# A streaming-encoder block: the sum gates' weights loaded in four places, the first rows' residual add on GpSimd, v ahead of the last scores

**Trace summary.** The page is one execution under the profiler, slowest core; times in us unless marked ns, Lnnn a source line. Parts: engine busy times, 40 slices in busy tenths (PEclk is TensorE's granted clock), DMA queues, the critical chain, the costliest instruction groups (busy, mean ns, idle before and its releaser), DMA issues.

```text
span 625.4 us, 10630 instructions; the slowest of 8 cores (615.8 to 625.4 us)
## 1 busy us (share of the span) xinstructions
PE 554.4 (89%) x2853; PEld 251.2 (40%) x2910; DVE 368.8 (59%) x634; ACT 349.3 (56%) x587; POOL 166.0 (27%) x180
## 2 busy tenths in 40 slices
PE   2869789999999960999899969999999999999986
PEld 0324344444444420444344424444444444444442
DVE  0477997987687740566533324554556546556576
ACT  5478688778777870478625343434344434443464
POOL 2011531332455540223523321122121222121200
PEclk9979999999999995899899999999999999999999
DMA  8997600087333388000580585123422232221323
GB/s 167 201 173 188 158 19 10 9 111 133 84 78 77 78 125 153 8 10 10 84 128 1 101 169 64 45 78 85 102 84 69 62 75 67 85 68 51 118 85 117
DMA packets 38888, 55.19 MB, mean 88 GB/s; under 512 B 27440, under 2 KB 27824, under 8 KB 37296
## 3 DMA queue, kind: packets, MB, share of 16 engines
q1 hardware_dynamic: 35088, 37.05, 22.8%
q0 software_dynamic: 3744, 17.47, 18.5%
HBM read 57.29 MB, written 8.39 MB: 105 GB/s over the span
## 4 chain that ended last, share of the span: by engine, by line
PE 64%; DMA 14%; DVE 8%; issue 7%; ACT 5%; SPq 1%; POOL 0%; DVEq 0%; ACTq 0%; POOLq 0%
PE bank L1168 46%; PE bank L1199 12%; DMA ktB<-kT 5%; DMA xC<-x 2%; DMA xT<-xT 2%; DMA WAq<-w_A 2%; DVE hT L850 2%; DMA x1T<-x1b 2%; DVE cE L888 1%; DVE yo L1094 1%; PE bank L1230 1%; PE bank L1244 1%; SPq L267 1%; PE bank L1250 1%; PE bank L1216 1%
## 5 line engine op out<-in xcount | busy, mean ns | idle before, releaser
L402 POOL TENSOR_TENSOR ypT<-ta,tb 128x512 bf16<-128x512 f32 x32 | 40.5, 1266 | 135.9 <-DVE tb L1057 135.9
L1168 PE MATMUL bank<-hT,Wzb 128*128 128x512 bf16 x251 | 61.5, 387 | 4.4 <-DVE ta L1054 4.2
L1168 PE MATMUL bank<-hT,Wza 128*128 128x512 bf16 x251 | 59.9, 380 | 0.3
L363 POOL TENSOR_TENSOR U<-Gst,dec 128x512 bf16<-128x512 f32 (+1 forms) x30 | 25.7, 856 | 127.9 <-DVE Gst L947 111.7
L1168 PE MATMUL bank<-Wg,x1T 128*128 128x512 bf16 x250 | 57.2, 379 | 2.1 <-DMA x1T<-x1b 1.8
L1168 PE MATMUL bank<-Wout,ypT 128*128 128x512 bf16 x250 | 57.4, 379 | 0.5 <-issue 0.2
L1054 DVE TENSOR_TENSOR ta<-ta,bank 128x512 f32<-128x512 f32 x32 | 21.9, 685 | 57.2 <-PE bank L1168 57.2
L1168 PEld LDWEIGHTS bank<-hT,Wzb 128*128 128x128 bf16 x256 | 25.3, 99 | 35.5 <-issue 6.2
L931 DVE TENSOR_TENSOR smk<-bank,maskcs 128x512 bf16<-128x512 f32 x32 | 22.0, 686 | 27.4 <-PE bank L1231 27.4
L1168 PEld LDWEIGHTS bank<-Wg,x1T 128*128 128x128 bf16 x256 | 24.6, 98 | 32.3 <-issue 3.8
L925 DVE CAST vb<-bank 128x512 bf16<-128x512 f32 x32 | 22.0, 687 | 25.8 <-PE bank L1168 25.6
(11 more groups left out here) (146 smaller groups left out, 1131.4 us busy)
## 6 DMA issues: line engine op xcount, KB each, us to landing
xT<-xT SPq DMA_DIRECT2D x16, 512.0 KB, 8.1
xC<-x SPq DMA_DIRECT2D x16, 512.0 KB, 5.1
out<-yo SPq DMA_DIRECT2D x12, 512.0 KB, 3.4
stage<-w_ab SPq DMA_DIRECT2D x8, 512.0 KB, 6.2
Wza<-w_z POOLq DMA_DIRECT2D x2, 1024.0 KB, 17.3
Wzb<-w_z POOLq DMA_DIRECT2D x2, 1024.0 KB, 22.5
Wout<-w_out POOLq DMA_DIRECT2D x2, 1024.0 KB, 13.9
Wg<-w_g POOLq DMA_DIRECT2D x2, 1024.0 KB, 19.0
```

The lines of the kernel that those rows point to most:

```text
L363: pool.tensor_tensor(out=U[G % 2][:, 0:nb, :], in0=Gst[:, 0:nb, :], in1=dec[S % 2][:, 0:nb, tt:tt + 1].to_broadcast([128, nb, 128]), op=AL ...
L402: pool.tensor_tensor(out=ypT[s % 2][:, fb, :], in0=ta[n % 2], in1=tb[n % 2], op=ALU.add).then_inc(g_yp, 1)
L1168: ins = pe.matmul(out, lhsT=l, rhs=r, start=(i == 0), stop=(i == n - 1))
```

**Old kernel.**

| what | value |
|---|---|
| time, median of 3 | 627.78 us (627.66 to 629.04) |
| time of the profiled execution | 627.01 us |
| its span, slowest core (core 4) | 625.4 us; cores 615.8 to 625.4 us |
| TensorE matmuls busy | 554.4 us, 89% |
| VectorE, ScalarE, GpSimd busy | 368.8, 349.3, 166.0 us |
| chain that ended last | PE 64%, DMA 14%, DVE 8%, issue 7%, ACT 5% |
| DMA ktB<-kT in that chain | 5% |

**Computes.**

```python
h = rms_norm(x, norm_pre[i])
proj = h @ w_in[i]
qA, fA, iA, gA, qB, kB, vB, gB, aB, zA, zB = jnp.split(proj, split_points, axis=-1)
...
o_a = head_rms_norm(o_a, head_norm_a[i], H_A) * jax.nn.silu(gA)
log_alpha = jax.nn.log_sigmoid((aB @ w_gla_up[i] + b_gla[i]).astype(jnp.float32)) / GLA_TAU
o_b = gated_linear_attention_chunked(...)
o_b = head_rms_norm(o_b, head_norm_b[i], H_B) * jax.nn.silu(gB)

y = jax.nn.sigmoid(zA) * (o_a @ w_branch_a[i]) + jax.nn.sigmoid(zB) * (o_b @ w_branch_b[i])
y = y @ w_out[i]
x = x + rms_norm(y, norm_post[i])
e = rms_norm(p[i] @ w_ple[i], norm_ple[i])
x = x + jax.nn.sigmoid(x @ w_ple_gate[i]) * e
```

**Patch.**

- Each of pairs 8 to 11 begins with one quarter of the sum gates' weights: Wza's first half, Wzb's first half, Wza's second half, Wzb's second half. Pair 10 had all four.
- For row block 0 the residual add is one GpSimd instruction (`x1_rows`) in place of two on VectorE, and x1 is turned by TensorE and copied by ScalarE in place of a DMA transpose.
- In pairs 14 and 15 `v_rows` comes ahead of `scores`.
- The low-rank projection (WBa) waits for one output gate less; in branch A's pairs `o_squares(G0)` and `gate_o(G0)` come one step earlier.

```diff
@@ GpSimd, pairs 0 to 13
-                if p == 10:
-
+                if 8 <= p < 12:
+
+                    h = (p - 8) // 2
                     pool.wait_ge(p_v, 16)
-                    for h in range(2):
-                        pool.dma_start(out=Wza[:, 4 * h:4 * h + 4].rearrange("p a b c -> p (a b c)"),
-                                       in_=wz_d[:, 4096 * h:4096 * (h + 1)]).then_inc(d_wza[h], 16)
-                        pool.dma_start(out=Wzb[:, 4 * h:4 * h + 4].rearrange("p a b c -> p (a b c)"),
-                                       in_=wz_d[:, 8192 + 4096 * h:8192 + 4096 * (h + 1)]).then_inc(d_wzb[h], 16)
+                    W, c, done = (Wza, 0, d_wza) if p % 2 == 0 else (Wzb, 8192, d_wzb)
+                    pool.dma_start(out=W[:, 4 * h:4 * h + 4].rearrange("p a b c -> p (a b c)"),
+                                   in_=wz_d[:, c + 4096 * h:c + 4096 * (h + 1)]).then_inc(done[h], 16)
@@ GpSimd, rows
+            def x1_rows(t):
+                pool.wait_ge(d_xc[t % 2], 16 * (t // 2 + 1))
+                pool.wait_ge(v_yn, 2 * (t + 1))
+                pool.tensor_tensor(out=xC(t), in0=xC(t), in1=yo(t), op=ALU.add).then_inc(g_x1, 1)
...
                 power(sty[t % 2][:, 3:4], sty[t % 2][:, 2:3], v_ym, t + 1, g_yr)
+                if t == 0:
+                    x1_rows(0)
                 summed(8 + 2 * t)
@@ SyncE
-                if t >= 1:
+                if t >= 2:
                     x1_turned(t - 1)
@@ ScalarE
                     decays_A(j0, 0, 2 * i)
                     o_log(G0 - 1)
                     o_rstd(G0 - 1)
+                    o_squares(G0)
                     decays_A(j0 + 1, 1, 2 * i + 1)
-                    o_squares(G0)
...
-                act.wait_ge(v_x1, 2 * (t + 1))
-                if t >= 1:
-                    act.wait_ge(d_x1T[(t - 1) % 2], 16 * ((t - 1) // 2 + 1))
+                if t == 0:
+                    act.wait_ge(g_x1, 1)
+                else:
+                    act.wait_ge(v_x1, 2 * t)
+                if t == 1:
+                    act.wait_ge(p_xtr, 1)
+                elif t >= 2:
+                    act.wait_ge(d_x1T[(t - 1) % 2], 16 * (t // 2))
                 act.activation(out=x1b, in_=xC(t), func=AF.Copy).then_inc(a_x1b, 1)
...
                 if t >= 1:
+                    if t == 1:
+                        copy_x1T(0)
                     e_squares(t - 1, ne)
@@ VectorE
+                gate_o(G0)
                 if hh < 8:
                     block_scan(j0 + 1, s, 2 * i + 1, 1)
-                gate_o(G0)
                 state(G0)
...
                                              in1=gpost_bc[:, hs], op0=ALU.mult, op1=ALU.mult).then_inc(v_yn, 1)
+                    if t == 0:
+                        continue
@@ TensorE
                 if i == 0:
                     pe.wait_ge(d_wba, 16)
-                    pe.wait_ge(a_g, 2 * hh)
+                    if p == 6:
+                        pe.wait_ge(a_q, 16)
+                    else:
+                        pe.wait_ge(a_g, 2 * hh - 1)
...
                 pe.wait_ge(v_v, G0)
+                if p == 6:
+                    pe.wait_ge(a_g, 2 * hh - 1)
                 project(WBq, i, s - 4, bk[0]).then_inc(p_q, 1)
...
                 o_sums(G0 - 2)
-                scores(G0)
                 if p == 14:
                     pe.wait_ge(v_v, 28)
                 else:
                     pe.wait_ge(a_zb, 4)
                 v_rows(G0, 2)
+                scores(G0)
...
                 else:
+                    if t == 1:
+                        x1_cols(0)
                     e_proj(t - 1, ne)
```

More of the change, by code:

```diff
@@ L227, in build_nc @@
             sem(n) for n in ("p_za", "p_zb", "p_oa", "p_ob", "a_za", "a_zb", "v_ya", "v_yb", "g_yp")]
-        p_y, a_ysq, v_ym, g_yr, v_yn, a_x1b, p_xtr, a_x1T = [
-            sem(n) for n in ("p_y", "a_ysq", "v_ym", "g_yr", "v_yn", "a_x1b", "p_xtr", "a_x1T")]
+        p_y, a_ysq, v_ym, g_yr, v_yn, g_x1, a_x1b, p_xtr, a_x1T = [
+            sem(n) for n in ("p_y", "a_ysq", "v_ym", "g_yr", "v_yn", "g_x1", "a_x1b", "p_xtr", "a_x1T")]
         p_e, a_esq, v_em, g_er, v_en, p_gt, a_gt, v_ge, v_out = [
@@ L302, in x1_turned @@
                     sp.wait_ge(p_gt, 2 * (t - 1))
-                if t == 0:
-                    sp.wait_ge(g_oT, 32)
                 sp.dma_start_transpose(out=x1T[t % 2], in_=x1b).then_inc(d_x1T[t % 2], 16)
@@ L782, in cast_x1_halves @@
                     hs = slice(hf * 512, (hf + 1) * 512)
-                    act.wait_ge(v_x1, 2 * t + hf + 1)
+                    act.wait_ge(v_x1, 2 * t + hf - 1)
                     if hf == 0 and t == 12:
@@ L786, in cast_x1_halves @@
                     elif hf == 0:
-                        act.wait_ge(p_xtr, t - 12)
+                        act.wait_ge(p_xtr, t - 11)
                     ins = act.activation(out=x1b[:, hs], in_=xC(t)[:, hs], func=AF.Copy)
@@ L791, in copy_x1T @@
             def copy_x1T(t):
-                act.wait_ge(p_xtr, t - 11)
-                act.wait_ge(p_gt, 2 * (t - 1))
+                act.wait_ge(p_xtr, max(t - 10, 1))
+                if t >= 2:
+                    act.wait_ge(p_gt, 2 * (t - 1))
                 act.activation(out=x1T[t % 2], in_=bankb(7).rearrange("p (k c) -> p k c", k=8),
@@ L1128, in gated_rows @@
                     dve.wait_ge(v_ge, 2 * t + hf + 1)
-                    dve.wait_ge(v_x1, 2 * t + hf + 1)
+                    if t == 0:
+                        dve.wait_ge(g_x1, 1)
+                    else:
+                        dve.wait_ge(v_x1, 2 * t + hf - 1)
                     dve.tensor_tensor(out=yo(t)[:, hs], in0=tg[:, hs], in1=xC(t)[:, hs],
@@ L1397, in x1_cols @@
                 pe.wait_ge(a_x1b, t + 1)
-                if t == 12:
+                if t == 0:
                     pe.wait_ge(d_ident, 16)
-                if t > 12:
-                    pe.wait_ge(a_x1T, t - 12)
+                    pe.wait_ge(a_rl, 32)
                 else:
-                    pe.wait_ge(a_rl, 32)
+                    pe.wait_ge(a_x1T, t - 11)
                 for k in range(8):
@@ L1495, in gate_proj @@
                 b0 = gate_banks(t)
-                if t < 12:
-                    pe.wait_ge(d_x1T[t % 2], 16 * (t // 2 + 1))
+                if t == 0:
+                    pe.wait_ge(a_x1T, 1)
+                elif t < 12:
+                    pe.wait_ge(d_x1T[t % 2], 16 * ((t + 1) // 2))
                 else:
-                    pe.wait_ge(a_x1T, t - 11)
+                    pe.wait_ge(a_x1T, t - 10)
                 for hf in halves:
```

**After the run.** Run time went down by 3.7%.

| | before | after |
|---|---|---|
| time, median | 628.41 us (627.66 to 629.89, 4 runs) | 610.21 us (604.62 to 614.22, 4 runs) |
| ratio, 95% interval | | 0.9631 [0.9591, 0.9672] |
| the same comparison on another chip | 627.61 us | 605.93 us (602.42 to 608.59), ratio 0.9621 [0.9549, 0.9693] |
| span of the slowest core, profiled execution | 625.4 us | 607.1 us (time 608.69 us) |

The ratio goes by the two of six executions of the change in which neither die lagged by over 1% (604.62 and 606.20 us); in the others, the profiled one among them and one of 667.15 us, the cores of one die were granted a lower TensorE clock for stretches, so 605 us is the time to judge by. The change makes the kernel about 3.7% faster, 23 us.

The account below looks back on a forecast made before the run. TensorE was taken to bound this part, its largest wait coming from four weight quarters loaded at one pair's head. Gains of 20.5 + 1.5 + 1.7 + 1.5 + 0.5 = 25.7 us take 627.8 to 602 us, range 598 to 609.

Parts of the forecast that it names:

- the split of the sum gates' weights: Pairs 8 to 11: one quarter per pair holds the keys about 7 us, costing 0 to 2 us; 20.5 us gained.
- The way to no gain that I named: Pairs 8 to 11: each quarter holds keys some 13 us, all wait 5 us; about 628 us (within 0.2%: chance 0.02).
- v ahead of the last scores: Pairs 14 and 15: v's work ahead of the last scores fills most of a 2.2 us wait; 1.7 us gained.
- The first rows' x on GpSimd: Row block 0: multiplication freed from x's arrival (4.2 us), but ScalarE's copy waits through a slower add; 1.5 us gained.
- The low-rank projection and the order of the squares: Projection freed from the second output gate returns 1.5 of 2.6 us; reordered squares and gating give an estimated 0.5 us.

**Why the prediction was right about the stall, and where its gain was too high.**

**What the change did, by the numbers.** The kernel went from 628 to about 605 us (ratio 0.963). The main cause is the split of the sum gates' weights, whose four loads at the head of one pair (pair 10) had held a turned key block for 28.35 us and TensorE for 20.47 us: with the split alone the kernel took 607.5 us, and with everything else of the change but the four loads together again it took 623.7 us, with a TensorE stall of 20.6 us on the turned keys. By the mean of the eight cores' spans, the split is worth 19.8 us alone and 19.4 us in the full change (22.6 less 3.2).

**Why one burst held the keys for 28 us.** Two DMA queues share the core's engines: the loads are GpSimd's, the transposes SyncE's. Counted from the packets of the trace of the kernel before, core 4, where the transpose was issued at 221.40 and landed at 249.75:

```
from us   load packets (8 KB)      transpose packets
222       57, 748 ns each           0
225       54, 973 ns                33, 30 ns
231       51, 912 ns                52, 31 ns
237       61, 784 ns                63, 31 ns
243       64, 718 ns                64, 31 ns
246       42, 670 ns               116, 22 ns
219-252  512                       544
```

From 226 us on the two go one for one while the load runs, and each small packet pays for a large one. A turned key block is 544 packets of 30 ns or less, and four quarters are 512 packets of 0.7 to 1.0 us: the transpose was nearly as long in packets as the whole burst, so it landed with the burst's end. With no load beside it a turned key block landed in 2.4 us. After the change a quarter is 128 packets; on one core (core 0 of the first profile) the transpose was issued at 216.40, the last load packets started in the microsecond from 222, and 308 transpose packets went out in that same microsecond. The transpose was held 9.46 us there. The packets give two more parts of a hold. Beside a load already issued, the first transpose packet went out 4.8 us after the issue before the change and 3.3 to 4.3 us after it behind a quarter, against 1.1 to 1.2 us with no load; why was not tried. And a transpose issued before the load is held too: on the slowest core of the changed kernel it was issued at 193.87 us and the quarter at 194.16, its 512 packets of 256 bytes were out before the load's first, and its last 32 packets, of 4 bytes, then went between those of the load, 8.08 us in all. The Trainium skill, "DMA: Bandwidth & Descriptors", section "Queues, rings and completion order", has each DMA engine go round the queue rows that have work, a packet at a time. The trace agrees with it: 64 against 64 packets in the 3 us from 243.

**What a held transfer costs.** Only what it overruns. The keys issued at the head of pair 10 are wanted 8.2 us later, those issued at the head of pair 11 22.8 us later (235.90 to 258.71, in the kernel with all four quarters there). The same four quarters cost 20.6 us of stall from the head of pair 10 and 5.16 us from the head of pair 11, though a transpose was held 27.2 us there; what ended last was the next transpose, issued at 250.05, wanted at 258.71 too and held 13.47 us. Behind single quarters the longest hold of a core was 6.1 to 9.5 us, so pairs 8 and 10 wait 0 to 2 us. I had estimated about 7 us held by one quarter's share, 0 to 2 us of stall and 20.5 us of gain; the stall was right and the gain came 1 us short. That the hold was near 7 us is in part luck, since it does not scale with the load alone: 2 to 3 us of it are the later first packet. The way to no gain that I named, each quarter holding the keys for 13 us and every pair waiting 5 us, did not come about: no hold behind one quarter was longer than 9.5 us.

**The step that failed: v ahead of the last scores.** I counted 1.7 us gained, for filling a 2.2 us wait for the last keys. The wait was filled, and a longer one came behind it: the sum of squares waits for ScalarE's rstd (2.75 us), which comes from the same kT through u, the squares and a table load. From kT to the first matmul of the weighted sum it was 4.89 us with v ahead and 4.97 us without. And it costs something. On 12 of 16 cores the single idle piece is followed by 3.40 us at a granted clock of 0.50 (1.2 of 2.4 GHz), which falls on the matmuls of the gates (3.33 us for eight, not 1.89 us), on the path; with the scores ahead it falls on v's matmuls, which have time. On the four cores where no such stretch follows, the stage takes 31.5 us, as with the scores ahead (31.5 to 31.8 us); on the twelve it takes 32.8 to 33.2 us. The change with the scores ahead again took 603.3 us, and its mean span was 1.5 us lower. That number lies between two chips, each beside its own runs of the kernel before; the stage itself, 31.6 us in the mean of the cores against 32.4 and 32.9 us in the two profiles of the full change, bears out 0.8 to 1.3 us. So this term was -0.8 to -1.5 us and not +1.7 us, a miss of about 3 us.

**The first rows' x on GpSimd.** I counted 1.5 us. TensorE no longer waits for the multiplication behind x's arrival (4.2 us on the slowest core before, 1.8 us on the least), and ScalarE's copy of x1 behind the 2.34 us add on GpSimd now holds back the next sigmoid. That is the wait I named; it costs TensorE 1.3 us on the slowest core and up to 3.2 us on others. With this part undone the kernel took 607.0 to 610.4 us and the mean span rose by 3.1 us, but the stages that can be compared gave 1.1 us in sum: 0.7 us in the four units behind the first rows, 1.3 us in the last ones, where a transpose of x1 landed 1.35 us late at the ninth row block in the kernel before and on time after, less 0.4 us between and 0.5 us in the first rows' stretch. The first rows' stretch varies by more than that from kernel to kernel; by the mean of the cores it is 32.1 to 34.3 us (33.2 in the mean) in the three profiled kernels with VectorE's add, 31.8 to 32.6 us (32.2) in the five with GpSimd's. With 1.0 us gained there the stages come to 2.6 us. The size is 1 to 3 us, and why the ninth block's transpose lands in time was not tried.

**The low-rank projection and the order of the squares.** I counted 1.5 and 0.5 us. TensorE's waits for the output gate in front of the low-rank projection fell from 2.6 to 0.4 us on the slowest core. Where nothing else held it, the stretch of tiles 4 to 12 got 0.9 us shorter (70.7 to 69.8 us) and that of tiles 12 to 20 0.7 us (57.8 to 57.0 us, in the kernels with no load there), 1.7 us in all. They were not run apart.

**The sum.** Forecast 25.7 us; found, by mean span, 19.4 for the split, 3.1 for the first rows, -1.5 for v, and by what is left 1.6 for the projection and the squares (1.7 by their stages): 22.6 us, the measured difference, which the last term meets by construction. The term for v is up to 3.2 us off (2.5 us by the smaller stage figure), most or all of the distance of 3.1 us from 25.7 to 22.6; the split's 1.1 us too little and the first rows' 1.6 us too much nearly cancel. The slowest core, which sets the time, gains a little less than the mean: in one execution it lost 7.8 us in pair 4 to a turned key of branch A held 15.07 us behind branch B's weights.

**What to carry to other kernels.**

Before splitting or moving a load, list the small transfers issued behind it or just ahead of it, on any queue, and when each is wanted; a load costs what it makes the earliest of them overrun, so its place counts as much as its size. A wait that is filled by other work is only gained if nothing downstream hangs on the same producer: follow the producer (here kT to u, squares, table load, rstd) to the next wait before counting it. And where an idle piece must be, it is best left ahead of work that has slack, since a slow stretch behind it, where one comes, falls on what comes next.

**What the runs showed of the hardware that was not expected.**

- A DMA transpose beside a load goes packet for packet with it, 31 ns against 0.7 to 1.0 us: 544 packets that take 2.4 us alone took 28 us behind 512 load packets, and up to 9.5 us beside 128. Issued 0.29 us before the load it was still held 8.08 us.
- The same idle piece of 2.75 us of TensorE was followed by 3.4 us at half the clock on some cores and by none on others of the same execution, and that alone moved the stage between 31.5 and 33.2 us.
- In the first profile of the change cores 4 and 5 were granted 0.81 for 72 us in 12 pieces, cores 6 and 7 for 34 us in 4, and cores 0 to 3 never; no core of the kernel before had it in its profile, and none of the same kernel on another chip, which was as busy (TensorE 92% against 93%). The Trainium skill, "TensorE: Matmul & The Clock Gate", section "Seeing it yourself", has a die go to 13/16 soon after a third core starts dense matmuls and stay there while the load lasts. Here eight cores worked densely for 600 us and mostly kept 1.00, so the measurement decides for this kernel.
